# The first expert's tokens taken by products with a scaled 0/1 matrix, and token norms from presummed squares, in a two-layer decoder step

### What does this kernel compute?

```python
h = h + cross_attention(rmsnorm(h, norm_xattn[i]), mem_k[i], mem_v[i], w_xq[i], w_xo[i])
hn = rmsnorm(h, norm_ffn[i])
h = h + moe_swiglu(hn, ...)

def rmsnorm(x, g):
    return x * lax.rsqrt(jnp.mean(x * x, axis=-1, keepdims=True) + RMS_EPS) * g

def moe_swiglu(h, w_router, w_gate, w_up, w_down):
    logits = h @ w_router                      # 8 experts
    top_v, top_i = lax.top_k(logits, 2)
    top_w = jax.nn.softmax(top_v, axis=-1)
    gates = sum of one_hot(top_i, 8) * top_w
    for e in range(8):
        out = out + gates[..., e:e + 1] * swiglu(h, w_gate[e], w_up[e], w_down[e])
```

### What was edited?

For expert 0 in the first pass, gather, scaling and turning are replaced. VectorE builds 0/1 tiles for expert 0 with the token's inverse norm in place of 1 (`sfn`). TensorE multiplies the token rows `ytok` with them, feature block by feature block: 24 products that pick the tokens, scale them and leave them turned in four banks (`tokens_picked`). ScalarE and VectorE split the result per feature block, with the gain as the scale (`tokens_picked_hi`, `tokens_picked_lo`), and the first two pieces wait for feature blocks one by one. The index products and the gates of expert 0 come after the four opening pieces. The sums of squares are taken by VectorE from `hT` during `o1`, folded into one tile, and summed by TensorE (`tsum`), in place of ScalarE's squares of `ytok`; job `yb` is split into `yb` and `yc` around it.

```diff
 TensorE
-        residual_turned("yb", 1)
+        residual_turned(1, 0, 2)
+        y = aux("tsum")
+        pe.wait_ge(sq_done, SQ["moe"])
+        for tt, n_rows in TT:
+            mm = pe.matmul(y[0:n_rows, tt:tt + 1], sq[:, 0, tt * P:tt * P + n_rows], ones[:, 0:1], ...)
+        mm.then_inc(aux_ready, 1)
+        residual_turned(1, 2, 3)
...
+        def tokens_picked(pair, dst):
+            for job in TURNED[pair // 2]:
+                pe.wait_ge(*job_out(*job))
+            for k in range(2):
+                d = (2 * pair + k) * P
+                for tt, n_rows in TT:
+                    mm = pe.matmul(dst[:, k * P:(k + 1) * P], ytok[0:n_rows, tt, d:d + P], sfn[0:n_rows, tt, :], ...)
+            mm.then_inc(xt_ready if pair % 2 else xt0_ready, 1)
...
             for k in range(4):
+                if picked and k < 3:
+                    pe.wait_ge(xe0_done, 3 * half + k + 1)
+                elif picked:
+                    pe.wait_ge(xel_done, half + 1)
...
-            indices(ps, 0, first=opens)
-            tokens_turned(ps, 0, 0)
-            tokens_turned(ps, 0, 1, TB)
+            if opens:
+                pe.wait_ge(sfn_built, 1)
+                for j in range(2):
+                    pe.wait_ge(*job_out("pos", j))
+                for pair, dst in enumerate((XB, TB, ACC[0], ACC[1])):
+                    tokens_picked(pair, dst)
...
             for p in range(OPEN):
                 piece(ps, 0, p - OPEN, 0, p, 0)
+            if opens:
+                pe.wait_ge(xel_done, 2)
+                indices(ps, 0, first=True)
 ScalarE
-        squares("ya", 0)
-        for tt, n_rows in enumerate(ROWS):
-            job_copy("yb", tt, ytok[0:n_rows, tt, 512:D], n_rows)
-        squares("yb", 1)
-        act.wait_ge(tok_sum, 7)
-        act.activation(small[:, 2:5], small[:, 45:48], ACT.Sqrt, bias=eps_r, scale=1.0 / D).then_inc(tok_root, 1)
+        act.activation(small[:, 46:47], eps_r, ACT.Sqrt)
+        job_copy("yb", 0, ytok[:, 0, 512:D])
+        act.wait_ge(aux_ready, AUX["tsum"] + 1)
+        act.activation(small[:, 2:4], job_bank("tsum")[:, 0:2], ACT.Sqrt, bias=eps_r, scale=1.0 / D)
+        act.activation(small[0:TS, 4:5], job_bank("tsum")[0:TS, 2:3], ACT.Sqrt, ...).then_inc(job_out("tsum")[0], 1)
+        job_copy("yb", 1, ytok[:, 1, 512:D])
+        job_copy("yc", 0, ytok[0:TS, 2, 512:D], TS)
...
+        def tokens_picked_hi(pair, src):
+            act.wait_ge(xt_ready if pair % 2 else xt0_ready, pair // 2 + 1)
+            for k in range(2):
+                ins = act.activation(xeh[:, 2 * pair + k, 0:CAP], src[:, k * P:(k + 1) * P], ACT.Copy,
+                                     scale=vecs[:, 2 * pair + k, V_FFN + 1:V_FFN + 2])
 VectorE
-            if f < KT - 1 and n < FIRST["o1"]:
+            if f < KT - 1:
                 own(dve.tensor_tensor(sq[:, f - 1:f + 1, :], hT[:, f - 1:f + 1, :], hT[:, f - 1:f + 1, :], ALU.mult))
...
         add_residual(ND - 1)
-        own.settle()
+        last_square()
         dve.wait_ge(aux_ready, AUX["route"] + 1)
...
         dve.sem_inc(mask_done, 1)
-        split(ND - 1 + SPLIT)
+        own(dve.tensor_tensor(rt[:, 12, :, 0:1], top2, top1, ALU.subtract))
+        dve.wait_ge(*job_out("tsum"))
+        own(dve.reciprocal(inv_tok[:, 0:2], small[:, 2:4]))
+        own(dve.reciprocal(inv_tok[0:TS, 2:3], small[0:TS, 4:5]))
...
+        for tt, n_rows in enumerate(ROWS):
+            ins = dve.tensor_scalar(sfn[0:n_rows, tt, :], iota[0:n_rows, :], rt[0:n_rows, 2, tt, 0:1], rt[0:n_rows, 12, tt, 1:2],
+                                    ALU.is_equal, ALU.mult)
+        ins.then_inc(sfn_built, 1)
...
+        split(ND - 1 + SPLIT)
...
-            build_sf(0)
-            slots_out(ps, 0, 0, first=True)
             if isinstance(ps, int) and ps == 0:
+                for pair, src in enumerate((XB, TB, ACC[0], ACC[1])):
+                    tokens_picked_lo(pair, src)
+                for p in range(OPEN):
+                    piece(ps, 0, p - OPEN, 0, p, 0)
+                build_sf(0)
+                slots_out(ps, 0, 0, first=True)
+                gates()
                 dve.wait_ge(ld_frow, 16)
-                gates()
-            tokens_normed(ps, 0, 0)
-            for half in range(2):
-                tokens_lo(ps, 0, half, 0, (XB, TB)[half])
-            for p in range(OPEN):
-                piece(ps, 0, p - OPEN, 0, p, 0)
```

More of the change, by code:

```diff
@@ L145 @@
 ROWS = (P, P, TS)
+TURNED = ((("ya", 0), ("ya", 1), ("ya", 2)), (("yb", 0), ("yb", 1), ("yc", 0)))
 SCATTER = ((0, 0), (1, 0), (2, 0), (0, 1), (1, 1), (2, 1))
@@ L155 @@
     + [("rms_ffn0", 1), ("rms_mix1", 1), ("state_t", 4), ("pconv", len(PE_CONV)), ("ln_a1", 1), ("k_tok1", 4), ("ln_b1", 1), ("c_tok", 4)]
-    + [(n + "1", c) for n, c in _ATT] + [("ya", 3), ("route", 1), ("yb", 3), ("pos", 2)]
+    + [(n + "1", c) for n, c in _ATT] + [("ya", 3), ("route", 1), ("yb", 2), ("tsum", 1), ("yc", 1), ("pos", 2)]
 ):
@@ L175 @@
 XN = {n: 8 * i for i, n in enumerate(["mix0", "mixed", "conv"])}
-SQ = {n: i + 1 for i, n in enumerate(["mix0", "in_v", "xatt0", "ffn0", "mix1", "xatt1"])}
+SQ = {n: i + 1 for i, n in enumerate(["mix0", "in_v", "xatt0", "ffn0", "mix1", "xatt1", "moe"])}
 class Own:
@@ L307, in build_step @@
     zeros = at("zeros", [P, 2, D], F32, c_off + 8192)
+    sfn = at("sfn", [P, 3, CAP], F32, c_off + 4096)
     grow = at("grow", [P, D], F32, c_off + 20480)
@@ L350, in build_step @@
         sem(n) for n in ("h_done", "hTl_done", "xel_done", "oel_done", "y_added", "sf_built", "prep_done", "pos_moved"))
-    ld_frow, wr_scaled, tok_sum, tok_root = (sem(n) for n in ("ld_frow", "wr_scaled", "tok_sum", "tok_root"))
+    ld_frow, wr_scaled, sfn_built, xt0_ready, xe0h_done, xe0_done = (
+        sem(n) for n in ("ld_frow", "wr_scaled", "sfn_built", "xt0_ready", "xe0h_done", "xe0_done"))
     v_scaled, v_summed, va_in, vb_in, vc_in, vd_in, dq_done = (
@@ L606, in gather @@
             pool.wait_ge(idx_done, 8 * ps + e + 1)
-            if 8 * ps + e > 0:
-                pool.wait_ge(xt_ready, 2 * (8 * ps + e))
+            pool.wait_ge(xt_ready, 2 * (8 * ps + e))
             pool.indirect_dma_start(xg[:, :], None, tokens_dram,
@@ L634, in run_pass @@
                 pool.wait_ge(zeroed, 48 * (ps + 1))
-            gather(ps, 0)
+            if ps > 0:
+                gather(ps, 0)
             for e in range(EXPERTS - 1):
@@ L639, in run_pass, with store_tokens @@
             parts(ps)
-        def store_tokens(name, half):
+        def store_tokens(half):
             cols = slice(half * 512, (half + 1) * 512)
-            for tt in range(3):
-                pool.wait_ge(*job_out(name, tt))
+            for job in TURNED[half]:
+                pool.wait_ge(*job_out(*job))
             pool.dma_start(tokens_dram[0:TP, cols].rearrange("(t p) d -> p t d", p=P), ytok[:, 0:2, cols]).then_inc(tok_stored, 16)
@@ L649, in _ @@
         pool.sem_inc(ot_free, 1)
-        store_tokens("ya", 0)
+        store_tokens(0)
         pool.wait_ge(piece_done, ND)
         pool.dma_start(frow[:, :], a["norm_ffn"][1:2, :].to_broadcast([P, D])).then_inc(ld_frow, 16)
-        store_tokens("yb", 1)
+        store_tokens(1)
         pool.wait_ge(tok_stored, 64)
@@ L932, in _, with residual_turned @@
         TT = ((0, P), (1, P), (2, TS))
-        def residual_turned(name, half):
-            for tt, n_rows in TT:
-                y = aux(name, tt)
+        def residual_turned(half, first, last):
+            for tt, n_rows in TT[first:last]:
+                y = aux(*TURNED[half][tt])
                 for kk in range(4):
@@ L955, in _ @@
         product("o1", 3, x_hi, x_lo, (x_done, XW["att1"]))
-        residual_turned("ya", 0)
+        residual_turned(0, 0, 3)
         pe.wait_ge(wr_scaled, 1)
@@ L961, in _ @@
         logits(route, 4, KT).then_inc(aux_ready, 1)
-        residual_turned("yb", 1)
+        residual_turned(1, 0, 2)
+        y = aux("tsum")
+        pe.wait_ge(sq_done, SQ["moe"])
+        for tt, n_rows in TT:
+            mm = pe.matmul(y[0:n_rows, tt:tt + 1], sq[:, 0, tt * P:tt * P + n_rows], ones[:, 0:1], start=(tt == 0), stop=True,
+                           skip_group_check=True)
+        mm.then_inc(aux_ready, 1)
+        residual_turned(1, 2, 3)
         pe.wait_ge(mask_done, 1)
@@ L996, in tokens_turned @@
         def tokens_turned(ps, e, half, dst=XB):
-            pe.wait_ge(xn_ready, 2 * (8 * ps + e) + half + 1)
+            pe.wait_ge(xn_ready, 2 * (8 * ps + e) + half - 1)
             if half == 1 and dst is XB:
@@ L1003, in tokens_turned @@
             mm.then_inc(xt_ready, 1)
+        def tokens_picked(pair, dst):
[4 more added lines that the diff above has]
+                for tt, n_rows in TT:
+                    mm = pe.matmul(dst[:, k * P:(k + 1) * P], ytok[0:n_rows, tt, d:d + P], sfn[0:n_rows, tt, :],
+                                   start=(k == 0 and tt == 0), stop=(tt == 2), skip_group_check=True)
+            mm.then_inc(xt_ready if pair % 2 else xt0_ready, 1)
```

(109 more changed lines are left out.)

### What does the profiler show before the change?

How to read it: one execution, slowest core, us unless ns; L and a number is a source line. 1 busy time by engine, 2 the same in 40 slices (tenths; PEclk the granted TensorE clock), 3 DMA queues, 4 the chain that set the end, 5 groups by cost and what they waited for, 6 DMA issues and landing times.

```text
span 1770.2 us, 23386 instructions
## 1 busy us (share of the span) xinstructions
PE 1681.0 (95%) x9458; PEld 1441.4 (81%) x9458; DVE 1415.6 (80%) x1655; ACT 1109.9 (63%) x1163; POOL 90.6 (5%) x94
## 2 busy tenths in 40 slices
PE   6998799999998888879999999999999999999997
PEld 6988569999998786568888888888888888888875
DVE  6576857665689968548988888888889889898897
ACT  3543754443454456537777777777777777777775
POOL 1000110000010001000000000000010000000000
PEclk9999999999999999979999999999999999999999
DMA  9645844655653358439999999999999999999993
GB/s 312 228 164 178 297 176 153 190 179 182 209 184 101 120 172 293 152 137 340 380 367 383 373 374 382 371 377 379 366 380 377 371 384 370 377 379 373 376 384 141
DMA packets 286374, 505.91 MB, mean 286 GB/s; under 512 B 8294, under 2 KB 100806, under 8 KB 285716
## 3 DMA queue, kind: packets, MB, share of 16 engines
q1 hardware_dynamic: 271904, 449.41, 71.9%
q0 software_dynamic: 13856, 54.75, 8.5%
q10 hardware_dynamic: 500, 0.18, 0.0%
HBM read 491.93 MB, written 13.33 MB: 285 GB/s over the span
## 4 chain that ended last, share of the span: by engine, by line
PE 84%; DVE 11%; ACT 2%; DMA 1%; issue 1%; ACTq 0%; DVEq 0%; POOLq 0%
PE bank L1070 17%; PE bank L1069 17%; PE bank L1068 17%; PE bank L698 8%; PE bank L699 8%; PE bank L700 8%; DVE cv L1910 4%; PE bank L722 3%; DVE wlo L1532 2%; PE bank L829 1%; PE bank L878 1%; DVE kv L1775 1%; PE bank L886 1%; DVE wlo L2022 1%; PE bank L714 0%
## 5 line engine op out<-in xcount | busy, mean ns | idle before, releaser
L2022 DVE TENSOR_TENSOR wlo<-raw,whi 128x2048 fp32r<-128x2048 f32 x333 | 761.7, 2288 | 110.4 <-ACT whi L1430 109.5
L1430 ACT ACTIVATE whi<-raw 128x2048 fp32r<-128x2048 f32 x333 | 638.6, 1918 | 210.5 <-PE bank L1070 210.5
L1068 PE MATMUL bank<-whi,xeh 128*128 128x512 f32 x896 | 356.6, 398 | 1.9 <-DVE wlo L2022 1.3
L1070 PE MATMUL bank<-whi,xel 128*128 128x512 f32 x896 | 353.7, 395 | 0.0
L1069 PE MATMUL bank<-wlo,xeh 128*128 128x512 f32 x896 | 351.8, 393 | 0.0
L698 PE MATMUL bank<-xh,whi 128*128 128x264 f32 (+1 forms) x1056 | 306.5, 290 | 15.0 <-DVE xl L1625 8.0
L699 PE MATMUL bank<-xl,whi 128*128 128x264 f32 (+1 forms) x1056 | 300.5, 285 | 0.0
L700 PE MATMUL bank<-xh,wlo 128*128 128x264 f32 (+1 forms) x1056 | 300.3, 284 | 0.0
L1532 DVE TENSOR_TENSOR wlo<-raw,whi 128x2048 fp32r<-128x2048 f32 (+1 forms) x93 | 211.6, 2276 | 106.9 <-ACT whi L1137 106.3
L1137 ACT ACTIVATE whi<-raw 128x2048 fp32r<-128x2048 f32 (+1 forms) x93 | 175.8, 1890 | 138.9 <-PE bank L700 137.7
L698 PEld LDWEIGHTS bank<-xh,whi 128*128 128x128 f32 x1056 | 199.9, 189 | 18.2 <-issue 17.6
(11 more groups left out here) (330 smaller groups left out, 1856.7 us busy)
## 6 DMA issues: line engine op xcount, KB each, us to landing
raw<-in_moe_w_gate SPq DMA_DIRECT2D x112, 1024.0 KB, 6.2
raw<-in_moe_w_up SPq DMA_DIRECT2D x112, 1024.0 KB, 6.7
raw<-in_moe_w_down SPq DMA_DIRECT2D x112, 1024.0 KB, 6.6
kv<-in_cache_mem_k POOLq DMA_DIRECT2D x16, 1024.0 KB, 6.4
raw<-in_b_w_pw SPq DMA_DIRECT2D x12, 1024.0 KB, 5.4
raw<-in_ffn_w_gate SPq DMA_DIRECT2D x11, 1024.0 KB, 5.3
raw<-in_ffn_w_up SPq DMA_DIRECT2D x11, 1024.0 KB, 5.4
raw<-in_w_xk SPq DMA_DIRECT2D x8, 1024.0 KB, 8.1
```

Source lines behind the costliest of these rows:

```text
L1068: pe.matmul(y[:, :], x_hi, w_hi, start=starts, stop=False)
L1070: mm = pe.matmul(y[:, :], x_lo, w_hi, start=False, stop=stops)
L1430: act.activation(whi[:, n % SPLIT, :], raw[:, n % RAW, :], ACT.Copy).then_inc(hi_done, 1)
L2022: dve.tensor_tensor(wlo[:, n % SPLIT, :], raw[:, n % RAW, :], whi[:, n % SPLIT, :].bitcast(F32), ALU.subtract).then_inc(lo_done, 1)
```

### How long did it take before?

| | |
|---|---|
| median of 3 runs | 1771.9 us (1771.3 to 1774.54) |
| profiled execution | 1771.97 us, span 1770.2 us, mean granted clock 0.983 |
| TensorE busy (matmul) | 1681.0 us, 95% of the span |
| VectorE busy | 1415.6 us, 80% |
| ScalarE busy | 1109.9 us, 63% |
| HBM read | 491.93 MB |
| chain that ended last | PE 84%, DVE 11%, ACT 2%, DMA 1% |

### Faster or slower?

Slower: a run takes 0.99% more time than it did.

The changed kernel is slower: 1791.38 us in the median (1786.63 to 1793.27, 4 timings) against 1772.8 us for the kernel before, ratio 1.0099 with an interval of 1.0082 to 1.0116. Its traced execution took 1786.63 us, span 1784.9 us, mean granted clock 0.978.

The account below looks back on a forecast made before the run. TensorE was taken to wait for a chain up to the first expert product, then to set the pace; 7.5 + 1.0 - 5.5 - 0.7 - 1.2 = 1.1 us gained gave 1770.8 us, range 1767.0 to 1774.6.

Parts of the forecast that it names:

- 24 picking products cost 24 x 0.25 = 5.9 us at worst: Ahead of the first expert product: 24 picks at the half-clock pace of the eight turns (1.97 us), 5.9 us.
- 6 to 8 us gained at the start: First expert product at 782.6 us at worst or about 780.5, not 788.53: 6 to 8 us gained, say 7.5.
- The clock should rise earlier too, worth about 1 us: At the first expert products: the clock, 0.71 even in the second window of products, rises earlier, about 1 us gained.
- TensorE stands 5.5 us at the moved index products: Behind the fourth opening piece: TensorE waits 5.5 us for VectorE's tiles; index products 0.7 us, clock fall 1.2 us more.
- Slower if the picks go wholly at half clock and the stand drops the clock, about 1775.8 us: Slower case: picks wholly at half clock, clock down for two further pieces after the stand, about 1775.8 us; chance of slower 0.12.

### Why was the prediction wrong?

The prediction was 1770.8 us (1767.0 to 1774.6 us), 1.1 us gained; the changed kernel took 1791.38 us, and 1786.86 us in a second set of timings, where the kernel before took 1772.8 and 1772.27 us. It moved the other way, because the picks, the products that take the tokens, were priced 9 us too low, so that the gain at the start, which was to pay for the stand behind the fourth piece, became a loss. The stand itself cost only a little more than its terms.

- **"24 picking products cost 24 x 0.25 = 5.9 us at worst": wrong, 15.03 us.** This was the step that failed. The price was taken from the turns of the same size (transposes by TensorE), eight in 1.97 us. But a turn is one instruction, and a float32 product with another matrix is two. A row of the kernel before showed it, its three index products as x6:

```profile
777.87 1.50 PE L991 MATMUL bank<-val,sf 128*128 128x3 f32 x6 [3.47 <-DVE sf L2028]
```

  The 24 picks ran as 48 instructions of 0.313 us at half clock, 0.626 us to a product, 2.5 times the assumed price: twice the instructions, and each dearer than a turn (0.246 us). Why a single one is dearer wasn't tested; the weight load of a pick took 0.33 us in the median and that of a turn 0.23 us. Eight of the 24 picks multiply only the 8 sample rows and are no cheaper: from start to end an instruction of theirs took 0.50 us, and one of the others 0.46 us (instructions overlap). With the operands rounded to the format fp32r, so that a pick is one instruction, the picks took 8.20 us and the kernel 1779.43 us. The Trainium skill, page "FP8 and Floating Point Precision", section "TensorE Precision Notes", says that a true float32 product goes through the array four times; the traces agree in direction only, with 0.626 us against 0.342 us for the rounded product.
- **"6 to 8 us gained at the start": a loss of 3.7 us.** In two traces that begin alike, the first expert product came at 786.71 us with gather and turns and at 790.37 us with the picks. The positions (each token's place in its expert's list) were ready 0.35 us sooner (773.62 against 773.97 us), where 0.5 us later was forecast. But the picks began 1.79 us behind them, not 1.05 us, because they also waited for the largest of the experts' counts (0.67 us idle in the row of the picks), and 15 us of picks are longer than the wait for the gather that they replaced.
- **"The clock should rise earlier too, worth about 1 us": wrong.** It stayed at 0.50 through all the picks although TensorE was busy 5.00 of 5.00 us in each window, and rose after some 3 us of expert products. With the last two pairs of picks put behind the first piece, where the clock was up, the same 24 instructions took 4.18 us in place of 7.53 us.
- **"TensorE stands 5.5 us at the moved index products": right, 5.72 us.** The index products then cost 1.50 us, at half clock, where 0.7 us were given, and eight products behind them ran at half clock too, some 1.6 us (8 x 0.2), where 1.2 us were given. From the first expert product to the first of the fifth piece the changed kernel needed 19.8 us and the kernel before 12.8 us.
- **"Slower if the picks go wholly at half clock and the stand drops the clock, about 1775.8 us": came in part, and was far too low.** The picks did go wholly at half clock; the clock behind the stand was down for eight of the twelve products of one piece, where two pieces were forecast. But this case rests on the same 5.9 us for the picks, which had been reckoned at half clock already.
- **What was missed.** In both sets of timings of the changed kernel the traced execution was the shortest, and the others lie 4.0 to 6.6 us above it (mean granted clock 0.972 to 0.977 against 0.978 and 0.981). Where that time goes is open: both traces are of the shorter executions. With TensorE kept busy through the stand by products that nobody reads, the kernel took 1781.42 us and the excess was gone, which points to the stand; but with the picks in fp32r the stand was there as well, and the excess was only 0.8 to 4.2 us.

The two traces that begin alike add up: the changed kernel's span is 12.3 us longer, 3.7 us at the start, 7.0 us up to the fifth piece and 1.6 us at half clock behind it. The forecast was 1.1 us shorter. Of these 13.4 us, 12.2 us lie in the start (8.5 us gained with the clock's 1.0 us, against 3.7 us lost) and 1.2 us in the stand and what follows it (7.4 us forecast, 8.6 us measured).

The main cause of the measured time is the stand at the index products behind the fourth piece, whose tiles VectorE builds too late (5.72 us idle, 8.6 us with what follows it): with that build alone put ahead of the split of the picked tokens, the kernel took 1776.41 us, 10 to 15 us less. The rest, 0.22%, is put down to the picks, which cost where the forecast had them gain; with the last two pairs of them also put behind the first piece, the kernel took 1773.44 us, level with the kernel before. The presummed norms are not to blame: alone, with VectorE's split of the third opening piece placed so that it no longer begins ahead of the gather's issue, they took 1771.18 us, ratio 0.9996 (0.9985 to 1.0006).

### What carries over to other kernels?

Count instructions in the row, not calls in the source: a product that replaces a transpose of the same size cost 2.5 times as much here. When work is moved behind a stretch of products, look at what the engine that feeds it has to do in program order first; here one call that stood too late in VectorE's order cost 8 us in the traces and 10 to 15 us in the medians. A wait of TensorE ahead of dense work can be worth filling with products that nobody reads: 18 of them in the wait for the gather, together with the new norms, made a kernel that is 0.16% faster than the one before (1768.87 us, ratio 0.9974 to 0.9994). Each of the two alone, at ratios of 0.9992 and 0.9996, was too small to tell from nothing.

### What did the runs show of the hardware?

- The granted clock stayed at 0.50 while the picks ran back to back for 15.03 us, and rose some 3 us into the expert products behind them. In the kernel whose wait for the gather was filled with 512-column products it rose some 6 us into those (products from 777.56 us, clock 0.50 up to 783 us, 1.00 from 784 us). An instruction of the picks cost 0.314 us at 1.2 GHz and 0.174 us at 2.4 GHz. The Trainium skill, page "TensorE: Matmul & The Clock Gate", section "What's actually happening", has recent activity release the clock; by that rule the picks should have released it, and here they did not.
- An fp32r product of 128 columns took 0.34 us at half clock, no less than one of the two instructions of a float32 product (0.313 us).
- A VectorE split of 2.28 us that began 0.93 us ahead of GpSimd's issue of an indirect gather went with 2.25 us in place of 1.02 us for the issue, and 8.0 us in place of 4.3 us to the landing. One that began 0.47 us into the issue left both as they were.
